# Delta scan: both directions' outputs summed in two PSUM banks, and each step's scores by values moved into the next step

## The diff under test

Both output banks are first set to zero by a product of the identity with a zeroed state tile (two such products in layer 0, one in layer 1), in place of the constants' product of 512 columns; the one of 256 columns ahead of the second step goes away. Queries by state and scores by values of both directions then accumulate into bank 4 (context) or 5 (latent). Scores by values of step i are issued in step i+1, after queries by state of direction 0 and ahead of keys by state of direction 1, with the directions alternating; queries by state of direction 1 stand between the two directions' keys by values. The eight half-bank copies of ACT become one copy for each bank, and the eight adds of DVE go away.

```diff
@@ -97,7 +97,7 @@
-    "st_w": 14, "st_v": 14, "st_s": 14, "st_S": 14, "st_o": 16, "st_oc": 8, "st_oa": 8,
+    "st_w": 14, "st_v": 14, "st_s": 14, "st_S": 14, "st_Z": 1, "st_o": 8, "st_oc": 2,
...
@@ -1272,56 +1272,67 @@
                                            XT[rows[c], 2 * dr + hp, x, :], start=True, stop=True)
                     mm.then_inc(s.w_mm.up, 1)
 
-                def seen(i, dr):
-
-                    n = 2 * (2 * (i // 4) + i % 2) + dr + 1 - (0 if ctx_out else 4)
-                    return (s.st_oc if i % 4 < 2 else s.st_oa)(n)
-
-                pe.wait_ge(*s.u_ok(2))
-                keep_busy(0, 1)
+                def keys_times_state(i, dr):
+
+                    t, c = SCAN[dr][i] // 2, SCAN[dr][i] % 2
+                    pe.wait_ge(*s.st_S(2 * (i - 1) + dr + 1))
+                    pe.wait_ge(*s.w_ok(2))
+                    for a in range(2):
+                        mm = pe.matmul(bank[dr][rows[c], P * a:P * (a + 1)], wT[:, dr, c, 2 * t + a, :], S[:, dr, a, :],
+                                       start=True, stop=True)
+                    mm.then_inc(s.st_w.up, 1)
+
+                def queries_times_state(i, dr):
+
+                    t, c = SCAN[dr][i] // 2, SCAN[dr][i] % 2
+                    for a in range(2):
+                        at = BW * (t % 2) + P * a
+                        pe.matmul(bank[4 + t // 2][rows[c], at:at + P], qtilT[:, 2 * dr + a, P * t + CH * c:P * t + CH * (c + 1)],
+                                  S[:, dr, a, :], start=False, stop=False, skip_group_check=True)
+
+                def keys_times_values(i, dr):
+
+                    t, c = SCAN[dr][i] // 2, SCAN[dr][i] % 2
+                    if i:
+                        pe.wait_ge(*s.st_v(2 * (i - 1) + dr + 1))
+                    if i < 2 * NT - 1:
+                        for a in range(2):
+                            for hp in range(2):
+                                hh = 2 * a + hp
+                                mm = pe.matmul(bank[2 + dr][rows[hp], P * a + CH * hp:P * a + CH * (hp + 1)], kdec[dr][rows[c], t, CH * hh:CH * (hh + 1)],
+                                               vnew[rows[c], 2 * dr + hp, 2 * t + a, :], start=True, stop=True)
+                        mm.then_inc(s.st_s.up, 1)
+
+                def scores_times_values(i):
+
+                    for hh in range(NH):
+                        for dr in range(2):
+                            t, c = SCAN[dr][i] // 2, SCAN[dr][i] % 2
+                            g, x, at = 2 * dr + hh % 2, 2 * t + hh // 2, BW * (t % 2) + CH * hh
+                            mm = pe.matmul(bank[4 + t // 2][rows[c], at:at + CH], AT[rows[c], g, x, :], vnew[rows[c], g, x, :],
+                                           start=False, stop=True, skip_group_check=True)
+                    mm.then_inc(s.st_o.up, 1)
+
+                pe.wait_ge(*s.w_ok(1))
+                pe.wait_ge(*s.st_Z(1))
+                for b in range(0 if ctx_out else 1, 2):
+                    pe.matmul(bank[4 + b][:, :], ident, S[:, :, :, :].rearrange("p d a n -> p (d a n)"), start=True, stop=True)
                 pe.wait_ge(*s.u_ok(4))
                 pe.wait_ge(*s.gd_k(1))
                 for i in range(2 * NT):
-                    if i == 1:
-                        keep_busy(0, 1, 256)
-                    for dr in range(2):
-                        k = SCAN[dr][i]
-                        t, c = k // 2, k % 2
-                        tok = slice(P * t + CH * c, P * t + CH * (c + 1))
-                        if i:
-                            pe.wait_ge(*s.st_S(2 * (i - 1) + dr + 1))
-                            pe.wait_ge(*s.w_ok(2))
-                            for a in range(2):
-                                mm = pe.matmul(bank[dr][rows[c], P * a:P * (a + 1)], wT[:, dr, c, 2 * t + a, :], S[:, dr, a, :],
-                                               start=True, stop=True)
-                            mm.then_inc(s.st_w.up, 1)
-                            if k >= 2 * tiles[0]:
-                                if i >= (2 if ctx_out else 6):
-                                    pe.wait_ge(*seen(i - 2, dr))
-                                for a in range(2):
-                                    pe.matmul(bank[4 + 2 * dr + i % 2][rows[c], P * a:P * (a + 1)], qtilT[:, 2 * dr + a, tok],
-                                              S[:, dr, a, :], start=(a == 0), stop=False, skip_group_check=True)
-                    for dr in range(2):
-                        k = SCAN[dr][i]
-                        t, c = k // 2, k % 2
-                        if i:
-                            pe.wait_ge(*s.st_v(2 * (i - 1) + dr + 1))
-                        if i < 2 * NT - 1:
-                            for a in range(2):
-                                for hp in range(2):
-                                    hh = 2 * a + hp
-                                    mm = pe.matmul(bank[2 + dr][rows[hp], P * a + CH * hp:P * a + CH * (hp + 1)], kdec[dr][rows[c], t, CH * hh:CH * (hh + 1)],
-                                                   vnew[rows[c], 2 * dr + hp, 2 * t + a, :], start=True, stop=True)
-                            mm.then_inc(s.st_s.up, 1)
-                        if k >= 2 * tiles[0]:
-                            if i == 0:
-                                pe.wait_ge(*s.w_ok(dr + 1))
-                            for hh in range(NH):
-                                g, x = 2 * dr + hh % 2, 2 * t + hh // 2
-                                mm = pe.matmul(bank[4 + 2 * dr + i % 2][rows[c], CH * hh:CH * (hh + 1)], AT[rows[c], g, x, :],
-                                               vnew[rows[c], g, x, :], start=(i == 0 and hh == 0), stop=(hh == NH - 1),
-                                               skip_group_check=True)
-                            mm.then_inc(s.st_o.up, 1)
+                    seen = i >= 2 * tiles[0]
+                    if i:
+                        keys_times_state(i, 0)
+                        if seen:
+                            queries_times_state(i, 0)
+                        if i > 2 * tiles[0]:
+                            scores_times_values(i - 1)
+                        keys_times_state(i, 1)
+                    keys_times_values(i, 0)
+                    if i and seen:
+                        queries_times_state(i, 1)
+                    keys_times_values(i, 1)
+                scores_times_values(2 * NT - 1)
                 for q in range(MW):
                     g, half = q // 2, q % 2
                     br, b = (3, 2, 1, 0)[g // 4], 4 * (g % 2)
...
-                        pe.wait_ge(*s.st_oa(8 if ctx_out else 4))
+                        pe.wait_ge(*s.st_oc(2 if ctx_out else 1))
-                        if ctx_out:
-                            pe.wait_ge(*(s.mg_add(2 * g) if g else s.st_oa(8)))
+                        if ctx_out and g:
+                            pe.wait_ge(*s.mg_add(2 * g))
...
-                for i in (0, 1, 4, 5):
-                    for dr in range(2):
-                        k = SCAN[dr][i]
-                        if k >= 2 * tiles[0]:
-                            c = slice(CH * (k % 2), CH * (k % 2 + 1))
-                            act.wait_ge(*s.st_o(2 * (i - (0 if ctx_out else 4)) + dr + 1))
-                            act.copy(o_gdn[c, k // 2, :], bank[4 + 2 * dr + i % 2][c, 0:BW]).then_inc(s.st_oc.up, 1)
-                    if i == 1:
-                        gate_weight(0)
-                        gate_weight(1)
-                        if l == 0:
-                            act.dma_start(cond_rows[:, :, :].rearrange("p a n -> p (a n)"), d["cond_rows"].partition_broadcast(P)).then_inc(
-                                rows_in.semaphore, 16)
+                def scan_out(b):
+                    act.copy(o_gdn[:, 2 * b:2 * b + 2, :].rearrange("p t n -> p (t n)"), bank[4 + b][:, :]).then_inc(s.st_oc.up, 1)
+                gate_weight(0)
+                gate_weight(1)
+                if l == 0:
+                    act.dma_start(cond_rows[:, :, :].rearrange("p a n -> p (a n)"), d["cond_rows"].partition_broadcast(P)).then_inc(
+                        rows_in.semaphore, 16)
+                if ctx_out:
+                    act.wait_ge(*s.st_o(4))
+                    scan_out(0)
+                act.wait_ge(*s.st_o(8 if ctx_out else 4))
+                scan_out(1)
...
+                v.memset(S[:, :, :, :], 0.0).then_inc(s.st_Z.up, 1)
-                    for dr in range(2):
-                        k = SCAN[dr][i]
-                        if i % 4 >= 2 and k >= 2 * t0:
-                            skip = 0 if ctx_out else 4
-                            pp, j = slice(CH * (k % 2), CH * (k % 2 + 1)), 4 * (i // 4) + 3 - i % 4
-                            v.wait_ge(*s.st_oc(2 * (2 * (j // 4) + j % 2) + (1 - dr) + 1 - skip))
-                            v.wait_ge(*s.st_o(2 * (i - skip) + dr + 1))
```

(6 more changed lines are left out.)

## What the kernel has to compute

```python
def step(s, xs):
    u_n, w_n, k_n, gl_n = xs
    v_new = u_n - w_n @ s
    s_next = s * jnp.exp(gl_n)[..., None, None] + jnp.einsum("bhcd,bhce->bhde", k_n, v_new)
    return s_next, (s, v_new)

s_final, (s_prev, v_new) = lax.scan(step, s0, (u, w, k_dec, g_last))
o = jnp.einsum("nbhcd,nbhde->nbhce", qc * jnp.exp(G)[..., None], s_prev) + qk @ v_new
...
out_l = finish(ol_f + _flip(ol_b), zl)
out_c = finish(oc_f + _flip(oc_b), zc) if need_ctx else None
```

## Where the time went without the edit

| what | us |
|---|---|
| time, median of 3 runs (lowest to highest) | 2137.53 (2136.55 to 2137.76) |
| the profiled execution: time, span | 2136.34, 2134.5 |
| PE, DVE, ACT busy in the span | 2067.6, 1566.1, 1147.7 |
| layer 0: first keys by values to the first gate product | 297.35 to 319.16 |
| layer 1: the same | 1188.01 to 1207.21 |

### One profiled run, no edit

The page is one execution under the profiler, slowest core; times in us unless marked ns, Lnnn a source line. Parts: engine busy times, 40 slices in busy tenths (PEclk is TensorE's granted clock), DMA queues, the critical chain, the costliest instruction groups (busy, mean ns, idle before and its releaser), DMA issues. The chain is left out here.

```text
span 2134.5 us, 35847 instructions
## 1 busy us (share of the span) xinstructions
PE 2067.6 (97%) x14758; PEld 1716.1 (80%) x14758; DVE 1566.1 (73%) x2161; ACT 1147.7 (54%) x1541; POOL 143.4 (7%) x118
## 2 busy tenths in 40 slices
PE   8999899999999999998998999999999999999997
PEld 5887787888888888877877899788888888888886
DVE  4546765889567555447566667699999999999998
ACT  4253443333432222234644345588888888888886
POOL 0013520000000000000035100100000000000000
PEclk9999999999999999999999999999999999999999
DMA  6700034454155544413000544599999999999995
GB/s 264 266 26 2 3 122 158 178 217 173 65 222 195 199 189 193 171 62 116 23 1 4 218 179 158 211 395 384 372 383 374 396 377 385 377 378 383 372 421 198
DMA packets 68485, 470.12 MB, mean 220 GB/s; under 512 B 7712, under 2 KB 8672, under 8 KB 14048
## 3 DMA queue, kind: packets, MB, share of 16 engines
q1 hardware_dynamic: 62464, 441.62, 53.5%
q10 hardware_dynamic: 4704, 21.98, 2.6%
q0 software_dynamic: 1152, 4.19, 0.5%
HBM read 455.15 MB, written 12.62 MB: 219 GB/s over the span
## 5 line engine op out<-in xcount | busy, mean ns | idle before, releaser
L2476 DVE TENSOR_TENSOR wsp_l<-ring,wsp_h 128x1024 fp32r<-128x1024 f32 x528 | 643.0, 1224 | 48.3 <-ACT wsp_h L1585 13.0
L1585 ACT CAST wsp_h<-ring 128x1024 fp32r<-128x1024 f32 x528 | 554.8, 1053 | 136.3 <-PE bank L729 80.7
L727 PE MATMUL bank<-wsp_h,xTs_h 128*128 128x512 f32 x704 | 278.6, 396 | 1.4 <-DVE wsp_l L2476 0.7
L729 PE MATMUL bank<-wsp_h,xTs_l 128*128 128x512 f32 x704 | 274.5, 390 | 0.0
L728 PE MATMUL bank<-wsp_l,xTs_h 128*128 128x512 f32 x704 | 274.3, 390 | 0.0
L2106 ACT CAST dsp_h<-ring 128x1024 fp32r<-128x1024 f32 x66 | 69.2, 1048 | 244.3 <-PE bank L1460 172.7
L3084 DVE TENSOR_TENSOR dsp_l<-ring,dsp_h 128x1024 fp32r<-128x1024 f32 x66 | 80.9, 1225 | 145.5 <-ACT dsp_h L2106 145.2
L1353 PE MATMUL bank<-u_hi,gsp_h 128*128 128x512 f32 (+1 forms) x512 | 174.1, 340 | 0.0
L1353 PE MATMUL bank<-u_hi,gsp_l 128*128 128x512 f32 (+1 forms) x512 | 172.1, 336 | 0.0
L1353 PE MATMUL bank<-x_lo,gsp_h 128*128 128x512 f32 (+1 forms) x512 | 172.0, 336 | 0.0
L2382 DVE SCALAR_TENSOR_TENSOR products<-ring,cond_rows 128x1024 bf16<-128x1024 f32 x128 | 156.5, 1223 | 5.0 <-DVE dsp_l L3084 0.5
(11 more groups left out here) (400 smaller groups left out, 4098.4 us busy)
## 6 DMA issues: line engine op xcount, KB each, us to landing
ring<-in_moe_tiles_dram SPq DMA_DIRECT2D x264, 1024.0 KB, 7.1
ring<-in_ada_tiles_dram SPq DMA_DIRECT2D x48, 1024.0 KB, 4.8
ring<-in_ffn_tiles_dram SPq DMA_DIRECT2D x33, 1024.0 KB, 6.9
ring<-in_gate_tiles_dram SPq DMA_DIRECT2D x32, 1024.0 KB, 6.9
ring<-in_in_tiles_dram SPq DMA_DIRECT2D x22, 1024.0 KB, 4.9
arena<-in_branch_tiles_dram ACTq DMA_DIRECT2D x8, 1024.0 KB, 7.5
ring<-in_out_tiles_dram SPq DMA_DIRECT2D x8, 1024.0 KB, 4.8
x_rows<-arena SPq DMA_DIRECT2D x1, 3584.0 KB, 16.4
```

The costliest lines, as they stand in the source:

```text
L727: pe.matmul(o, xTs[0][:, kk, :], whi[:, k, :], start=(kk == 0), stop=False)
L729: mm = pe.matmul(o, xTs[1][:, kk, :], whi[:, k, :], start=False, stop=(kk == KD - 1))
L1585: act.copy(wsp[0][:, g % 4, :], half_slot(MOE0, g)).then_inc(s.gq_o.up, 1)
L2476: v.tensor_tensor(wsp[1][:, g % 4, :], half_slot(MOE0, g), wsp[0][:, g % 4, :], ALU.subtract).then_inc(s.gq_pt.up, 1)
```

## A guess before measuring

TensorE was taken to bound the scan's output steps, growing from 2.88 to 3.3 us; step costs and zeroing, less gains, were summed to near +5 us, giving 2142.2 us, range 2136.0 to 2146.0.

## On the chip

The edit hardly moved the run time (+0.33%).

The kernel got slower: 2145.99 us at the median of ten runs, against 2138.45 us for ten runs of the kernel before beside it, a ratio of 1.0033 with a 95% interval of 1.0025 to 1.0041, that is 5.3 to 8.8 us.

What follows compares the result with a forecast made beforehand.

Steps and rivals of the forecast that it cites:

- Adds and copies were off the path: Scan's output steps: TensorE never waits long for VectorE, so removing eight adds and the half-bank copies gains nothing.
- The lost overlap: Output steps: late scores split queries of direction 0 from keys by state of direction 1, which overlapped in other columns.
- The changes of tile shape: Output steps: six changes between 128-row and 64-row tiles, before two; 0.09 us each, 0.54 in all.
- strongest way to the other side: Output steps: tile changes drain nothing, scores hide behind queries and keys; steps of about 2.65 us, 2135.5 us in all.
- 4 for nine steps: Nine output steps at 3.3 us, 0.4 to 0.5 more than 2.88, cost about 4 us.
- 1.6 for the two last ones: The two last steps take the deferred scores as well and lose about 0.8 us each.
- 0.9 and 0.3 for zeroing: Zeroing two banks costs 0.9 us more than the constants' product; layer 1 pays about 0.3.
- less 0.4 and 0.6: Layer 1's first output step keeps the overlap, gaining about 0.4 us; the dropped 256-column product returns 0.6 in layer 0.

## Review

### Why the prediction was right, and where its sizes were off

The prediction said slower, by the way TensorE's products are lined up in a step of the delta scan, and named 2142.2 us, range 2136.0 to 2146.0, which is 4.7 us above the time then known of the kernel before. The kernel took 2145.99 us against 2138.45 for the kernel before beside it, 7.5 us more, a ratio of 1.0033 (1.0025 to 1.0041). The direction and the mechanism were right; the loss was larger than forecast, and that the time lies 0.01 us inside the range is luck.

**The main cause is the order.** With the order of before put back, and the new banks, the zeroing and the missing adds kept, a step took 2.88 us as it had before the change, and the kernel was at 1.0007 (0.9997 to 1.0016) of the time before. With the new order alone in the kernel before, steps took 3.55 us or more and it was at 1.0039 (1.0025 to 1.0054). Its two scans grew by 9.2 us, of which 3.4 were waits for VectorE that the changed kernel does not have; that leaves 5.8 for the order, and the zeroing adds 0.86. In the changed kernel a step with outputs takes 3.54 us.

**Adds and copies were off the path: right.** In the kernel before and in the changed one TensorE, not VectorE, sets the length of an output step, so taking away eight adds on VectorE and the half-bank copies on ScalarE bought nothing by itself. They do matter once scores run late: with the adds left in place and the new order, VectorE waited 1.08 us for the late scores and the next load of weights on TensorE then 1.03 us for new values.

**The lost overlap: right, and by the starts the larger part.** Queries by state of direction 0 and keys by state of direction 1 use opposite column halves and ran side by side: their eight passes took 0.49 us together (299.83 to 300.32). The change put the late scores between them, and they take 0.53 and 0.58 us one after the other, each with a change of tile shape behind it. Less what the changes cost, 0.09 us each behind them and 0.06 where 128-row tiles begin again, parting them costs about 0.4 of the 0.66 us (an estimate from these starts). With the scores moved behind those keys the step fell from 3.54 to 3.16 us, and the kernel to 1.0016 (1.0006 to 1.0025) of before. That move also takes away two changes of tile shape, so its 0.38 us is the price of both together. The remaining 0.28 us is overlap that did not come back: the order also puts keys by values of direction 1 last in a step, VectorE's new state of that direction is ready only at 309.95 in that kernel's trace, and the keys by state that need it begin at 310.01. In that kernel's first output step, where both states were ready, a step with the same four changes took 2.87 us. The prediction did not weigh this dependence.

**The changes of tile shape: right in kind, too small in size.** The prediction summed a step to 3.3 us with 0.09 us beyond the usual spacing for each of six changes. The missing 0.2 us lies in the stretches that begin with 128-row tiles after 64-row ones, 0.06 in each: two state products of a direction with the change behind them took 1.02 us where 0.96 was summed, keys by state and queries with theirs 0.58 each where 0.52 was summed. Each time 64-row tiles follow 128-row ones, the loading of weights stands idle for 0.17 us, and this now comes three times in a step. The Trainium skill (TensorEngine Tiling (Array Packing), section Tiling Modes) says that going to another tiling mode drains TensorE, while tiles of one mode load and run in parallel. The traces agree with both: 0.17 us of idle loading at the change, and interleaved starts of the two directions' state products in the same mode. What one change costs by itself was not measured, as no run changes their number alone.

**Late scores as such: no loss.** With the scores still one step late, but all state products first, then keys by values, then the scores, a step took 2.69 us, 0.19 under before. The prediction's strongest way to the other side had scores hiding behind other products and steps of 2.65 us. Such a step is possible, but by grouping equal tile shapes, not in the order of the change. VectorE then bounds it: an output step of that kernel without any scores lasts 2.70 us as well, TensorE waiting 0.56 us for the new state. Even then the kernel came out level, 1.0004 (0.9995 to 1.0014): zeroing two banks in place of one product of constants costs 0.86 us in layer 0 (1.92 against 1.06).

**The sum, mended.** The prediction's terms (4 for nine steps, 1.6 for the two last ones, 0.9 and 0.3 for zeroing, less 0.4 and 0.6) add up to 5.8 us, not to the 5 that it went on with. Measured, eight full steps (the prediction counted nine) at 0.67 us more (mean spacing 3.55 against 2.88) cost 5.4. The last step of each layer costs 0.9 more (3.39 and 3.40 against 2.51 and 2.50), 1.8 together; 0.8 each was forecast. Layer 1's first output step gives back 0.4 (2.90 to 2.50), as forecast. Zeroing costs 0.86 in layer 0, as forecast, and nothing in layer 1, where 0.3 was forecast. Layer 0's step without a state gives back 0.91 (1.99 to 1.08); 0.6 was forecast, for the constants' product of 256 columns that is dropped. The price fits the old order, where dropping the product made this step 0.63 us shorter (1.99 to 1.36), but not the new one: with the product put back in the changed kernel the step took 1.08 us too, since there it fills a wait of 0.60 us for VectorE's state. What shortens the step is that its scores have moved into the next one. All this makes 6.7 us, inside the measured 5.3 to 8.8. The first term is the one that was mis-sized: the prediction had nine steps at 0.4 to 0.5.

**The granted clock was not in the prediction, and is not the main cause.** In the profiled execution the clock was at half from 299 to 306 us, which made layer 0's scan and what leads into it 30.45 us long, 2.8 more than 27.68 (1.92 of zeroing in other runs and 25.76 for the same order at full clock). With the constants' products put back the clock stayed at 1.00 in both scans, the steps stayed at 3.55 us, and the kernel was at 1.0043 (1.0029 to 1.0057) of before. With the old order, runs with a low mean clock came as often with these products (5 of 11 under 0.9935) as without them (5 of 10). Over all runs with a clock on record, though, 23 of 56 with the shared banks were under that mark and 6 of 47 with the four banks. In the kernel with the old order and the shared banks the five under it took 2139.68 us at the median and the other five 2136.25, so by estimate about 1 us of the loss can come from there. What brings a low stretch into one execution and not into the next stays open.

### What to carry to other kernels

When products of different tile shapes share TensorE, read their starts, not their busy time: two products that lie side by side in disjoint columns look like plain program order until something is put between them. Work that is to fill gaps goes next to work of its own tile shape. Standing side by side is not enough, the inputs must be ready too: one order with four changes of shape in a step took 2.87 us where VectorE's state was there in time and 3.16 where it was not, against 3.54 for the order of the change with six. Before work is made to run late, look at who stands behind it in another engine's queue.

### What the runs showed of the hardware that was not expected

Both directions' score passes now go into one output bank, from different row halves into different partitions, and were no slower for it: sixteen loads of weights took 0.54 us (at 308.94) where eight of one direction alone had taken 0.54 us, 0.027 us from load to load against 0.058. Keys by values of one direction, which alternate between two column halves, load as closely: eight in 0.31 us. The Trainium skill (TensorEngine Tiling (Array Packing), section Restrictions and Gotchas) says that different row tiles cannot access one PSUM bank at the same time; no cost of that shows in these spacings.

A low stretch of the granted clock came at different places in different executions of nearly the same program: in layer 0's scan in one, in layer 1's scan in another (0.55 from 1192 to 1203 us, and 22.39 us for a scan that took 19.10 with the clock at 1.00 and the same order). A scan of 20 us can therefore differ by 3 us between two traces for this reason alone, which is why steps at full clock were compared here. Another low stretch is common to all eight traces: between 957 and 980 us, outside the scans, the mean clock was 0.70 to 0.85.
